# Attention of an eight-core transformer layer: tiles taken two at a time on TensorE, prompt groups ahead of sample groups, and the small jobs in PSUM bank 7 placed anew

## The chip, the cores and the metric

The kernel runs on the eight cores of one Trainium2 chip, the same program on each. Every core takes one sample sequence (1024 tokens) and two prompt sequences (256 tokens each), so 1536 tokens, with shared weights and no traffic between the cores. The metric is the device time in microseconds of the slowest core. Before the change the median of three runs is 768.44 us (765.54 to 782.89).

## The reference

One layer of a diffusion backbone. What matters here is attention: six heads, each with two query-key halves of 64 dimensions and a value of 128, and a difference of two softmaxes.

```
s = jnp.einsum('bhqcd,bhkcd->bhcqk', qblk, k).astype(jnp.float32) * scale
p = jax.nn.softmax(s, axis=-1)
a = p[:, :, 0] - lam * p[:, :, 1]
return jnp.einsum('bhqk,bhkd->bhqd', a.astype(v.dtype), v)
...
o = rmsnorm(o, subg) * (1.0 - lam_init)
mix = jnp.concatenate([fourier_mix(xf), o], axis=-1) @ w_out
x = x + gate1 * mix
```

Sample queries see 1024 own keys and 512 cached ones; prompt queries see the 256 keys of their own sequence. Before attention come the first modulation, the projections, the normalisation and rotation of queries and keys, and the Fourier mixing. Behind it come the output projection, a second normalisation and the gated feed-forward part.

## The kernel before, in words

Each engine has its program written out by hand, and semaphores join them. Attention is cut into 18 groups: for each head a sample group of queries 0 to 511, a prompt group (both prompts, 512 queries) and, at the end, a sample group of queries 512 to 1023. A sample group has 12 key tiles of 128 keys, a prompt group 2, so there are 156 tiles.

For one tile, `scores` (L707, L708) makes two 64-row products of 512 columns, one for each half, into a pair of PSUM banks; there are two pairs, (0,1) and (2,3), used in turn. ScalarE takes the exponential of the pair in one instruction of 1024 columns (L1018) into a ring of eight buffers. `weighted_values` (L728) multiplies the result with the values: eight products of 129 columns into banks 4 to 6, the sums of the softmax in the last column. `scores(t)` waits until the exponential of tile t-2 is done (`e_ok`).

At the end of a group VectorE copies banks 4 to 6 out (`evict`, L1221 to L1227), combines the two halves (`combine`, L1233 to L1238), and GpSimd squares them (L1475). Later VectorE sums the squares (L1244, L1247), ScalarE makes the reciprocal root (L987, L989), VectorE scales (L1252, L1254), TensorE transposes (`transposes`, L685), and VectorE writes the result into the mixing input (`to_mix`, L1259). Banks 4 to 6 exist once, so the first value products of a group wait for the copies of the last (`o_ev`).

PSUM bank 7 is the only one left, and all other jobs of this stage visit it one after the other. These visitors are 16 quarters of the modulation (`ada_quarter`, L658, evicted at L1264, their weights loaded by GpSimd's queue at L1451), the transpositions of the groups, the output projection of the prompt block (`out_proj`, L668, eight units of 3 + 3 + 2 products of 512 columns, evicted by `residual`, L1275) and a sum of squares over the new residual (L677). `bank7_free` makes each visitor wait for the eviction of the one before.

The order is set by tables that Python computes: `av_at` gives the value products of a step, `ada_step`, `tr_step`, `op_parts` and `ss_parts` the steps of the visitors, `fin_order` the order of all VectorE work and `pool_order` that of GpSimd. Within an engine nothing overtakes: what waits holds all behind it.

Of the kernel before, what the change touches and what calls it, by code (L numbers as in the profile page):

```python
# [24 lines left out]
def build_nc():  # L25
# [31 lines left out]
    with es:  # L57
# [107 lines left out]
        wa1 = [carve(R0 + o_, [128, 8, 256], BF16) for o_ in (113024, 117120, 104736, 108832)]  # L165
# [127 lines left out]
        for hh in range(H):  # L293
            groups.append(("s", hh, 0))
            groups.append(("p", hh, 1024))
# [8 lines left out]
        NA = len(aun)  # L304
        pairs = [(0, 1), (2, 3)]

        av_at = []
        end_step = [0] * NG
        u_next = 0
        while u_next < NA:  # L310
            t = len(av_at)
            here = []
            while u_next < NA and u_next <= t - 2 and len(here) < (2 if t - u_next > 2 else 1):
                gi, ti, first, last = aun[u_next]
                if first and gi > 0 and t < end_step[gi - 1] + 2:
                    break
                if last:
                    end_step[gi] = t
                here.append(u_next)
                u_next += 1  # L320
            assert u_next >= min(t, NA) - NE + 2
            av_at.append(here)
        NSTEP = len(av_at)
        LN_AFTER, TR_AFTER = 8, 11
        ln_at = [min(end_step[g] + LN_AFTER, NA - 1) for g in range(NG)]

        no_av = [t for t in range(3, NSTEP) if len(av_at[t]) == 0]
        two_av = [t for t in range(3, NSTEP) if len(av_at[t]) == 2]
        p_last = [g for g in range(NG) if groups[g][0] == "p"][-1]
        q0_last = [g for g in range(NG) if groups[g][2] == 0][-1]  # L330
        ada_step = sorted(no_av[:9] + ln_at[:2] + ln_at[2:9:2] + [ln_at[7]])[:16]
        assert len(set(ada_step)) == 16
        taken = list(ada_step)
        tr_step = [0] * NG
        for g in range(p_last + 1):
            t = end_step[g] + TR_AFTER
            while t in two_av or any(abs(t - u) < 2 for u in taken):
                t += 1
            tr_step[g] = t
            taken.append(t)  # L340
        op_parts = []
        g, t = p_last + 1, tr_step[p_last] + 2
        while g < NG - 1 or len(op_parts) < 9:
            if t in two_av:
# [1314 lines left out]
```

## Time and profile before

| what | value |
|---|---|
| median of three runs | 768.44 us |
| profiled execution, its own time | 766.26 us |
| its span, core 0 | 765.2 us |
| spans of the eight cores | 760.0 to 765.2 us |
| PE busy | 691.3 us (90%) |
| DVE busy | 382.6 us (50%) |
| ACT busy | 357.0 us (47%) |
| POOL busy | 128.5 us (17%) |
| exponentials of the scores, L1018 | 156, from 196.5 to 378.9 us |
| granted TensorE clock, core 0 | 0.975 |

PE is TensorE, DVE VectorE, ACT ScalarE, POOL GpSimd. The busy shares are means over stages with different limits. Attention lies between the first scores at 194.9 us and the output projection of the sample blocks, which starts at 384.25 us. The profiled execution took 1.1 us more than its span, and it stands 2.2 us under the median.

### The profile page before, as it was taken

The numbers are of one execution on the slowest core, as the hardware profiler recorded it, in microseconds if no ns is written. First come the engines' busy times: TensorE is split into PE (matmuls) and PEld (weight loads), VectorE is DVE, ScalarE is ACT, GpSimd is POOL, SyncE is SP. The second block draws the span as 40 slices with busy tenths as digits, with TensorE's granted clock in tenths as the row PEclk, the third lists the DMA queues.
The fourth block names the chain that finished last, engine by engine and source line by source line (L and its number), as shares of the span: only waits on it lengthen the run. The fifth ranks groups of instructions, "written<-read, shape, count | busy, mean of one in ns | idle before, by whom it ended". The sixth has DMA issues, their size and how long they took to land.

```text
span 765.2 us, 13221 instructions; the slowest of 8 cores (760.0 to 765.2 us)
## 1 busy us (share of the span) xinstructions
PE 691.3 (90%) x4522; PEld 343.6 (45%) x4522; DVE 382.6 (50%) x682; ACT 357.0 (47%) x466; POOL 128.5 (17%) x178
## 2 busy tenths in 40 slices
PE   1339799999798998999799999999999999999998
PEld 0124354454465665555444444444444444444443
DVE  0342836566357767444676755555555555211111
ACT  2327546556888899888825533333233333000000
POOL 6001225356222213010013001110011000000000
PEclk9859999999989999999999999999999999999999
DMA  8999813812595619600009903322333122311111
GB/s 236 158 203 211 171 44 60 202 48 92 88 157 93 111 27 177 128 3 1 1 2 159 158 1 55 51 38 52 55 56 56 34 43 39 82 66 55 53 59 55
DMA packets 29600, 64.64 MB, mean 84 GB/s; under 512 B 5344, under 2 KB 12896, under 8 KB 28384
## 3 DMA queue, kind: packets, MB, share of 16 engines
q0 software_dynamic: 20640, 50.34, 37.2%
q1 hardware_dynamic: 8896, 13.46, 5.2%
q8 instruction: 39, 0.64, 0.4%
q14 instruction: 25, 0.20, 0.1%
HBM read 93.15 MB, written 9.44 MB: 134 GB/s over the span
## 4 chain that ended last, share of the span: by engine, by line
PE 75%; DVE 9%; DMA 5%; issue 5%; ACT 4%; POOL 1%; DVEq 0%; another core or an unknown queue 0%; ACTq 0%; POOLq 0%
PE ps_all L864 15%; PE ps_all L815 14%; PE ps_all L826 14%; PE ps_all L510 8%; PE ps_all L728 7%; DMA arena<-w_ada 5%; PE ps_all L707 4%; PE ps_all L612 3%; ACT arena L1018 2%; PE ps_all L775 2%; PE ps_all L668 2%; DVE arena L1290 2%; PE ps_all L610 1%; DVE arena L1238 1%; PE ps_all L519 1%
## 5 line engine op out<-in xcount | busy, mean ns | idle before, releaser
L1018 ACT ACTIVATE arena<-ps_all 128x1024 bf16<-128x1024 f32 x156 | 151.2, 1026 | 20.1 <-PE ps_all L708 19.5
L864 PE MATMUL ps_all<-arena 128*128 128x512 bf16 x528 | 114.1, 379 | 0.0
L826 PE MATMUL ps_all<-arena 128*128 128x512 bf16 x504 | 112.4, 379 | 0.8 <-DVE arena L1361 0.8
L815 PE MATMUL ps_all<-arena 128*128 128x512 bf16 x504 | 112.4, 379 | 0.7 <-DVE arena L1303 0.7
L728 PE MATMUL ps_all<-arena 128*128 128x129 bf16 x1248 | 97.3, 223 | 2.7 <-issue 1.4
L728 PEld LDWEIGHTS ps_all<-arena 128*128 128x128 bf16 x1248 | 72.2, 98 | 35.3 <-issue 34.5
L510 PE MATMUL ps_all<-arena 128*128 128x512 bf16 x336 | 82.6, 391 | 5.1 <-DVE arena L1124 3.8
L864 PEld LDWEIGHTS ps_all<-arena 128*128 128x128 bf16 x528 | 51.6, 98 | 62.4 <-issue 0.3
L826 PEld LDWEIGHTS ps_all<-arena 128*128 128x128 bf16 x504 | 49.3, 98 | 60.5 <-issue 1.2
L815 PEld LDWEIGHTS ps_all<-arena 128*128 128x128 bf16 x504 | 49.3, 98 | 60.4 <-issue 1.2
L1071 ACT ACTIVATE arena<-arena 128x1536 f32<-128x1536 f32 (+1 forms) x22 | 31.3, 1424 | 84.4 <-DVE arena L1364 75.6
L707 PE MATMUL ps_all<-arena 64*128 64x512 bf16 (+1 forms) x168 | 60.9, 374 | 6.8 <-ACT arena L1018 5.6
L1375 DVE SCALAR_TENSOR_TENSOR arena<-ps_all,mods,arena 128x512 f32<-128x512 f32 x24 | 18.0, 751 | 93.6 <-PE ps_all L864 93.6
L708 PE MATMUL ps_all<-arena 64*128 64x512 bf16 (+1 forms) x168 | 61.4, 377 | 0.0
L1368 DVE TENSOR_TENSOR arena<-arena,ps_all 128x512 bf16<-128x512 f32 x63 | 39.6, 683 | 37.2 <-ACT arena L1071 37.2
L1357 DVE SCALAR_TENSOR_TENSOR arena<-ps_all,vec,arena 128x1023 f32<-128x1023 f32 x22 | 28.2, 1282 | 58.6 <-ACT arena L1068 55.9
L510 PEld LDWEIGHTS ps_all<-arena 128*128 128x128 bf16 x336 | 33.2, 100 | 46.1 <-issue 11.8
L1063 ACT ACTIVATE arena<-ps_all,vec 128x1024 f32<-128x1024 f32 x22 | 26.5, 1203 | 48.5 <-PE ps_all L815 48.5
L1160 DVE SCALAR_TENSOR_TENSOR arena<-ps_all,vec,arena 128x512 f32<-128x512 f32 (+1 forms) x36 | 26.9, 748 | 29.0 <-ACT arena L934 27.5
L1481 POOL DMA_DIRECT2D arena<-w_gate x19 | 10.4, 547 | 161.8 <-PE ps_all L826 153.4
L925 ACT ACTIVATE arena<-ps_all 128x512 bf16<-128x512 f32 x36 | 21.5, 597 | 33.6 <-PE ps_all L510 33.1
L1475 POOL TENSOR_TENSOR arena<-arena 128x512 f32<-128x512 f32 x18 | 19.0, 1056 | 106.2 <-DVE arena L1238 106.2
(155 smaller groups left out, 802.0 us busy)
## 6 DMA issues: line engine op xcount, KB each, us to landing
arena<-w_ada POOLq DMA_DIRECT2D x24, 512.0 KB, 8.2
arena<-xT POOLq DMA_DIRECT2D x3, 2048.0 KB, 12.3
yT<-arena SPq DMA_DIRECT2D x24, 256.0 KB, 2.1
arena<-w_gate POOLq DMA_DIRECT2D x22, 256.0 KB, 3.9
arena<-w_up POOLq DMA_DIRECT2D x22, 256.0 KB, 4.6
arena<-w_down POOLq DMA_DIRECT2D x8, 704.0 KB, 7.9
arena<-xT POOLq DMA_DIRECT2D x8, 512.0 KB, 34.6
arena<-w_in POOLq DMA_DIRECT2D x3, 1024.0 KB, 36.9
```

What stands on the lines that cost most here:

```text
L510: ins = h.matmul(bank(pj_banks[u % 4]), win_slots[g][:, k, mc * 128:(mc + 1) * 128], hT[:, k, b * 512:(b + 1) * 512], start=(k == 0), stop ...
L707: h.matmul(bank(pr[0], n, c0), kt[0:64, :], q[0:64, :], start=True, stop=True)
L708: ins = h.matmul(bank(pr[1], n, c0), kt[64:128, :], q[64:128, :], start=True, stop=True)
L728: ins = h.matmul(o_region(r), E[:, r // 4, qb * 128:(qb + 1) * 128], v_tile(g, ti, qb), start=first and r % 3 == 0, stop=last, skip_group_ ...
L815: ins = h.matmul(bank(ffn_bank(f, b)), wg(f)[:, k, :], hT[:, k, b * 512:(b + 1) * 512], start=(k == 0), stop=(k == 7))
L826: ins = h.matmul(bank(ffn_bank(f, 3 + b)), wu(f)[:, k, :], hT[:, k, b * 512:(b + 1) * 512], start=(k == 0), stop=(k == 7))
L864: ins = h.matmul(bank(down_bank(j)), wd[d_][:, f, :], uT[:, f, b * 512:(b + 1) * 512], start=(f == 0), stop=(f == NFC - 1))
L1018: h.activation(out=E.rearrange("p c n -> p (c n)"), in_=ps_all[:, pr[0] * 512: pr[0] * 512 + 1024], func=AF.Exp, scale=0.125).then_inc(e_o ...
L1071: h.activation(out=t1[:, 0:cols], in_=t1[:, 0:cols], func=AF.Silu).then_inc(si_ok, 1)
L1160: h.scalar_tensor_tensor(out=dst, in0=src_, scalar=gcol, in1=ln_r[v % 2], op0=ALU.mult, op1=ALU.mult).then_inc(qn_ok, 1)
L1357: h.scalar_tensor_tensor(out=t1[:, 1:1024], in0=gs[:, 0:1023], scalar=w0, in1=t1[:, 1:1024], op0=ALU.mult, op1=ALU.add).then_inc(cv_ok, 1)
L1368: h.tensor_tensor(out=uT[:, f, b * 512:(b + 1) * 512], in0=t1[:, b * 512:(b + 1) * 512], in1=bank(ffn_bank(f, 3 + b)), op=ALU.mult).then_i ...
```

## The change

TensorE now goes in double steps. Double step p makes the scores of tiles 2p and 2p+1 in a row, and then the value products of tiles 2p-2 and 2p-1. A visitor of bank 7 has a place (p, 0), between scores and value products, or (p, 1), behind the value products. In each head the prompt group now comes first, so that every group has an even number of tiles and ends with a double step. All places are given anew: the transpositions of the first groups five double steps behind their group's end, the others and the modulation quarters by hand, and an output projection unit in three successive double steps from 43 to 66. The orders of VectorE and GpSimd follow from the new places. GpSimd issues two of the four first weight loads of the modulation sooner, into other slots.

```diff
         for hh in range(H):
+            groups.append(("p", hh, 1024))
             groups.append(("s", hh, 0))
-            groups.append(("p", hh, 1024))
...
-        av_at = []
...
+        p_end = [max(u for u in range(NA) if aun[u][0] == g) // 2 + 1 for g in range(NG)]
...
+        handover = set(p + 1 for p in p_end)
+        ln_at = [min(2 * p_end[g] + 8, NA - 1) for g in range(NG)]
+
+        def slot(p):
+
+            return (p, 0 if p in handover else 1)
+
+        ada_at = [slot(p) for p in (5, 8, 9, 10, 14, 15, 16, 18, 21, 22, 23, 25, 28, 29, 30, 32)]
+        tr_at = [slot(p_end[g] + 5) for g in range(q0_last)] + [(49, 0), (55, 0), (61, 0), (67, 0), (73, 0), (78, 1)]
+        op_at = [[(p, 1 if p == first and first != 43 else slot(p)[1]) for p in (first, first + 1, first + 2)]
+                 for first in (43, 46, 49, 52, 55, 58, 61, 64)]
+        ss_at = [(69, 1), (70, 1), (71, 1)]
...
+        def done(at):
+
+            return at[0] + (0.9 if at[1] else 0.4)
...
+        def combine_key(g):
+
+            return p_end[g] + (1.57 if p_end[g] + 1 in p_end else 0.6)
+
+        fin_order = sorted([(p_end[g] + 0.55, "ev", g) for g in range(NG)]
+                           + [(combine_key(g), "w", g) for g in range(NG)]
+                           + [(p_end[g] + 3.3, "ss", g) for g in range(NG - 1)]
+                           + [(p_end[g] + 4.75, "on", g) for g in range(NG - 1)]
+                           + [(done(tr_at[g]), "mix", g) for g in range(NG - 1)]
+                           + [(done(ada_at[n]), "ada", n) for n in range(16)]
+                           + [(done(ada_at[15]) + 0.05, "g2", 0)]
+                           + [(done(op_at[j][2]), "x1", j) for j in range(8)]
+                           + [(ss_at[2][0] + 1.7 + 0.8 * k, "h2", k) for k in range(8)])
...
+            for p in range(NP + 1):
+                if p < NP:
+                    scores(2 * p)
+                    scores(2 * p + 1)
+                visitors((p, 0))
+                if p > 0:
+                    weighted_values(2 * p - 2)
+                    weighted_values(2 * p - 1)
+                visitors((p, 1))
...
             h.wait_ge(qk_ok, 24)
+            load_wa1(0)
+            load_wa1(1)
```

The groups' last double steps (`p_end`) are 1, 7, 8, 14, 15, 21, 22, 28, 29, 35, 36, 42, 48, 54, 60, 66, 72 and 78. The first place where the order moves is TensorE's own, in a stretch without visitors. Before, with L707 and L708 the scores and L728 the value products of one tile:

```order
L707 MATMUL ps_all<-arena 128x512 [waits e_ok]
L708 MATMUL ps_all<-arena 128x512
L728 MATMUL ps_all<-arena 128x129 [waits e_ok]
L728 MATMUL ps_all<-arena 128x129 x7
L707 MATMUL ps_all<-arena 128x512 [waits e_ok]
```

Now, with L681, L682 and L702 for the same lines, and L642 (a part of the output projection) and L659 (the transposition) for L668 and L685, at the end of double step 48 and the start of 49, where a sample group has ended:

```order
L702 MATMUL ps_all<-arena 128x129 x7
L642 MATMUL ps_all<-arena 128x512 x2
L681 MATMUL ps_all<-arena 128x512 [waits e_ok]
L682 MATMUL ps_all<-arena 128x512
L681 MATMUL ps_all<-arena 128x512 [waits e_ok]
L682 MATMUL ps_all<-arena 128x512
L659 MATMUL ps_all<-cbf,arena 128x128 [waits f_on,x1_ok]
L659 MATMUL ps_all<-cbf,arena 128x128 x3
L702 MATMUL ps_all<-arena 128x129 [waits e_ok,o_ev]
```

Two scores stand in a row, each behind a wait for an exponential. The transposition stands ahead of the value products and waits for `x1_ok`, the eviction of the projection unit that ended one double step before.

The second place is VectorE at the end of a group in the stretch of the output projection. Before, with L1221 to L1227 the copies and the reciprocal, L1275 the residual that frees bank 7, and L1233 to L1238 the combination:

```order
L1221 COPY arena<-ps_all 128x387 [waits o_mm]
L1223 COPY arena<-ps_all 128x387 [waits o_mm]
L1225 COPY arena<-ps_all 128x258 [waits av_mm]
L1227 RECIPROCAL arena<-arena 128x8 [waits o_ev]
L1275 SCALAR_TENSOR_TENSOR arena<-ps_all,mods,arena 128x512 [waits op_mm]
L1233 SCALAR_TENSOR_TENSOR arena<-arena,lam_t 128x4 [waits f_rz]
```

Now, with L1200 to L1206, L1212 to L1217, L1254 and L1238 for the copies, the combination, the residual and the write into the mixing input:

```order
L1200 COPY arena<-ps_all 128x387 [waits o_mm]
L1202 COPY arena<-ps_all 128x387 [waits o_mm]
L1204 COPY arena<-ps_all 128x258 [waits av_mm]
L1206 RECIPROCAL arena<-arena 128x8 [waits o_ev]
L1212 SCALAR_TENSOR_TENSOR arena<-arena,lam_t 128x4 [waits f_rz]
L1214 TENSOR_TENSOR arena<-arena 128x4
L1217 SCALAR_TENSOR_TENSOR arena<-arena 128x128 [waits f_rho]
L1217 SCALAR_TENSOR_TENSOR arena<-arena 128x128 x3
L1254 SCALAR_TENSOR_TENSOR arena<-ps_all,mods,arena 128x512 [waits op_mm]
L1238 TENSOR_SCALAR arena<-ps_all,lam_t 128x512 [waits f_tr]
```

The residual has moved behind the combination. This order stands at the ends of the groups in double steps 48, 54, 60 and 66.

## Rows read from the trace of the kernel before

**Rows 1.** Groups by line, whole span: line, engine, shapes, count | busy, mean ns | idle before.

```profile
L1018 ACT ACTIVATE arena<-ps_all 128x1024 bf16<-128x1024 f32 x156 | 151.2, 1026 | 20.1 <-PE ps_all L708 19.5
```

**Rows 2.** Timeline of PE, a plain stretch: start, duration, engine, line, tile, count.

```profile
200.78 0.39 PE L707 MATMUL ps_all<-arena 64*128 64x512 bf16 x1
...
201.10 0.63 PE L728 MATMUL ps_all<-arena 128*128 128x129 bf16 x8
201.66 0.39 PE L707 MATMUL ps_all<-arena 64*128 64x512 bf16 x1
```

**Rows 3.** Timeline of PE and ACT, sixteen value products in a row.

```profile
230.92 0.39 PE L707 MATMUL ps_all<-arena 64*128 64x512 bf16 x1
231.46 1.02 ACT L1018 ACTIVATE arena<-ps_all 128x1024 bf16<-128x1024 f32 x1 [0.32 <-PE ps_all L708]
232.55 1.08 PE L728 MATMUL ps_all<-arena 128*128 128x129 bf16 x16
233.56 0.39 PE L707 MATMUL ps_all<-arena 64*128 64x512 bf16 x1
```

**Rows 4.** Timelines of ACT and PE, where PE waits for an exponential.

```profile
251.44 3.77 ACT L1018 ACTIVATE arena<-ps_all 128x1024 bf16<-128x1024 f32 x4 [0.75 <-PE ps_all L708]
252.61 0.37 PE L707 MATMUL ps_all<-arena 64*128 64x512 bf16 x1 [0.16 <-ACT arena L1018]
```

**Rows 5.** Timeline of PE, visitors of bank 7 between value products and scores.

```profile
220.43 0.54 PE L658 MATMUL ps_all<-sT,arena 128*128 128x2 bf16 x16
220.90 0.39 PE L707 MATMUL ps_all<-arena 64*128 64x512 bf16 x1
...
344.08 0.81 PE L668 MATMUL ps_all<-arena 128*128 128x512 bf16 x3
344.83 0.39 PE L707 MATMUL ps_all<-arena 64*128 64x512 bf16 x1
...
353.06 0.39 PE L685 MATMUL ps_all<-cbf,arena 128*128 128x128 bf16 x4
353.38 0.39 PE L707 MATMUL ps_all<-arena 64*128 64x512 bf16 x1
```

**Rows 6.** Timeline of ACT, other work ahead of an exponential.

```profile
350.02 0.29 ACT L987 ACTIVATE arena<-arena,epsc 128x4 f32<-128x4 f32 x1
350.54 0.63 ACT L1010 ACTIVATE arena<-arena 128x512 bf16<-128x512 f32 x1
351.08 1.00 ACT L1018 ACTIVATE arena<-ps_all 128x1024 bf16<-128x1024 f32 x1
```

**Rows 7.** Timelines of DVE and PE, a group's end with a bank-7 eviction behind it.

```profile
338.30 0.56 DVE L1221 COPY arena<-ps_all 128x387 f32<-128x387 f32 x1 [0.20 <-issue]
341.45 0.75 DVE L1259 TENSOR_SCALAR arena<-ps_all,lam_t 128x512 bf16<-128x512 f32 x1
342.56 0.81 PE L668 MATMUL ps_all<-arena 128*128 128x512 bf16 x3 [1.09 <-DVE arena L1259]
```

**Rows 8.** Timeline of PE and DVE, last value products of groups 11 and 16, and the tail.

```profile
296.10 1.54 PE L728 MATMUL ps_all<-arena 128*128 128x129 bf16 x16 [0.75 <-ACT arena L1018]
368.44 0.63 PE L728 MATMUL ps_all<-arena 128*128 128x129 bf16 x8
368.89 0.56 DVE L1221 COPY arena<-ps_all 128x387 f32<-128x387 f32 x1 [2.93 <-PE ps_all L728]
383.58 0.38 PE L685 MATMUL ps_all<-cbf,arena 128*128 128x128 bf16 x4 [3.98 <-DVE arena L1254]
```

**Rows 9.** L1018 on core 4: durations in ns, first and last start.

```profile
L1018 ACT ACTIVATE arena<-ps_all x156: 1006/1024/1080, 195.0 to 373.3; 128x1024 bf16<-128x1024 f32 x156
```

**Rows 10.** A pause of PE on core 0, and stretches with busy times and granted clock.

```profile
210.35 0.47 PE L728 MATMUL ps_all<-arena 128*128 128x129 bf16 x4 [1.39 <-issue]
...
210.00:220.00 10.00, 9.65 (x101) 5.85 (x101) 6.43 (x23) 6.70 (x7) 3.19 (x4) 0.66 1.03 157
380.00:390.00 10.00, 6.42 (x31) 2.99 (x32) 9.12 (x22) 0.00 (x0) 0.21 (x1) 0.83 0.01 2
```

More of the change, by code:

```diff
@@ L304, in build_nc @@
         NA = len(aun)
+        NP = NA // 2
         pairs = [(0, 1), (2, 3)]
-        av_at = []
[L308 to L344, printed above, removed]
-                t += 1
-            elif g < NG - 1 and t >= end_step[g] + TR_AFTER:
-                tr_step[g] = t
-                g, t = g + 1, t + 2
-            elif len(op_parts) < 9:
-                parts = [u for u in range(t, t + 5) if u not in two_av][:3]
-                op_parts.append(parts)
-                t = parts[2] + (4 if len(op_parts) == 8 else 2)
-            else:
-                t += 1
@@ L355, in build_nc @@
-        op_parts, ss_parts = op_parts[:8], op_parts[8]
+        p_end = [max(u for u in range(NA) if aun[u][0] == g) // 2 + 1 for g in range(NG)]
+        p_last = max(g for g in range(NG) if groups[g][0] == "p")
+        q0_last = max(g for g in range(NG) if groups[g][2] == 0)
+        handover = set(p + 1 for p in p_end)
[3 more added lines that the diff above has]
+        ada_at = [slot(p) for p in (5, 8, 9, 10, 14, 15, 16, 18, 21, 22, 23, 25, 28, 29, 30, 32)]
@@ L381, in k_tile @@
+        pool_order = sorted([(combine_key(g) + 0.9, "sq", g) for g in range(NG)]
+                            + [(done(ada_at[n - 4]) + 0.02, "wa", n) for n in range(4, 16)]
+                            + [(done(ada_at[15]) + 0.02, "wout", 0)]
+                            + [(p_end[p_last] + 1 + f, "gux", f) for f in range(NX)])
         def k_tile(g, ti, p_):
@@ L747, in early_up, with visitors @@
                 ins.then_inc(ux_mm, 1)
[L749 to L763 removed]
+            def visitors(at):
+                if at in tr_at:
+                    transposes(tr_at.index(at))
+                if at in ada_at:
+                    ada_quarter(ada_at.index(at))
+                for j in range(8):
+                    if at in op_at[j]:
+                        out_proj(j, op_at[j].index(at))
+                if at in ss_at:
+                    sumsq2_all(ss_at.index(at))
+            for p in range(NP + 1):
[7 more added lines that the diff above has]
+                visitors((p, 1))
             def sumsq2(i, m):
@@ L1459, in pool_program @@
             h.wait_ge(kc_ok, 6)
-            for n in range(4):
-                load_wa1(n)
+            load_wa1(2)
+            load_wa1(3)
             for key, what, n in pool_order:
```

43 lines of the change are left out of this document (7 added, 36 removed).

## The prediction

> **What bounds the kernel now.** I read the groups by line first. The exponentials, L1018, are 156 of 1026 ns [rows 1], and between 196.5 and 378.9 us they leave little room. TensorE is as full as ScalarE in this stage, so I went to the timelines. In a plain stretch scores start every 0.88 us: 0.32 us from scores to value products and 0.56 us for eight of these [rows 2]. Back to back, four exponentials take 3.77 us, so one every (3.77 - 1.02)/3 = 0.92 us [rows 4]. Both engines are full, and a visitor of bank 7 on TensorE or other work on ScalarE adds its whole length. Behind attention the chain is VectorE's: TensorE waits 3.98 us for it before the transposition at 383.58 us [rows 8].
>
> **The prices, from rows.** Sixteen value products in a row take 1.01 us until the next scores, against 1.12 us for two times eight, and from scores to an exponential on an idle ScalarE go 0.54 us [rows 3]. From the start of an exponential to the start of the scores that it releases go 252.61 - 251.44 = 1.17 us [rows 4]. A visitor starts 0.46 us after its eight value products, whose full length is 0.56, so it costs its length to the next scores less 0.10: a modulation quarter 0.47 - 0.10 = 0.37 us, three projection products 0.75 - 0.10 = 0.65 (two of them 0.43), a transposition 0.32 - 0.10 = 0.22 [rows 5]. On ScalarE a group's root adds 0.52 us and a square of the residual 0.54 [rows 6]. No row shows two scores of 512 columns in a row. They can't take less than one (0.32) nor more than two (0.64). I take 0.53, but the sum hardly uses it, as follows.
>
> **Part 1: the double step.** Call a(p) the start of its first scores and d(p) that of its second. The second waits for the exponential of tile 2p-1, and the value products of 2p-2 and 2p-1 are queued behind it although one of them could run. That exponential started at a(p-1) + 0.54 + 0.92, so d(p) = a(p-1) + 0.54 + 0.92 + 1.17 = a(p-1) + 2.63. Then a(p+1) = d(p) + 0.32 + 1.01 = a(p-1) + 3.97. So a plain double step takes **1.99 us**, though TensorE has only 0.53 + 1.01 = 1.54 us to do and ScalarE 1.83. Before, two steps take 1.77 to 1.83. What is gained on TensorE is lost again in the wait ahead of the value products. The gain comes back where visitors stand: those before added their whole length, now about half of it, as long as TensorE is not the longer chain.
>
> A row shows what underlies this: scores behind value products cost 0.56 + 0.32, and eight more value products only 0.45 more [rows 2, 3]. "Mode switching requires drain" (the Trainium skill, TensorEngine Tiling (Array Packing), Tiling Modes) says that going from 64-row to 128-row tiles empties the engine, and half as many switches would by it make the kernel faster. By that rule, the trace agrees that a switch costs; what it is worth depends on who waits.
>
> **Part 2: double steps 0 to 42.** I walk with these prices. The first group ends near 199.4 us; double steps 2 to 7 take 12.5. Of the four turns of seven double steps with modulation quarters the first takes 16.5 us, the others 16.75: 13.9 plain, 0.75 for half of the quarters, 0.75 for roots and transpositions, and some 1.3 because a quarter at (15,0), (22,0), (29,0) waits for the eviction of the one before, which VectorE makes only after the three copies. The seven without quarters take 15.2. The last value products of group 11 start at 199.4 + 12.5 + 16.5 + 3 x 16.75 + 15.2 = 293.8, against 296.10 plus about 1.0, so 297.1, in the profile [rows 8]. But core 0 lost 4.1 us there: its exponentials span 182.4 us, those of core 4 178.3 [rows 9], and its rows show a pause of 1.39 us, then a clock of 0.66 [rows 10]. I assume that one core loses this again, and count 98.9 us against 102.2 - 4.1 = 98.1: **+0.8 us**. The DMA is no bound: a weight load now has seven double steps (14 us) or more.
>
> **Part 3: double steps 43 to 72.** Here is the price that decides. Let A be the start of the last eight value products of double step 48. TensorE follows with two projection products, so a(49) = A + 0.99 and d(49) = A + 1.51. The transposition (49,0) is then due at A + 1.83, but waits for the residual, which VectorE has behind three copies and the combination. In the profile the same queue stands once: first copy at 338.30, the bank-7 eviction behind the combination at 341.45, TensorE goes on at 342.56, 4.26 us after the copy [rows 7]. The copy starts 0.45 us after A (368.44 to 368.89) [rows 8]. So the transposition runs at A + 4.71, **2.9 us late**, and the value products, the projection and the next scores are queued behind it. The walk goes on: value products A + 5.05, a(50) = A + 6.71, a(51) = 8.91, d(51) = 9.86 (a square on ScalarE), a(52) = 11.63, a(53) = 13.83, d(53) = 14.81 (a root), a(54) = 16.80, last products A + 17.9. Without the wait it is A + 15.05. The turns 48 to 54, 54 to 60 and 60 to 66 take 17.9 each, 42 to 48 takes 14.9 (nothing waits at 43), and 66 to 72, with fewer visitors, 17.15. Sum 85.8 us. The profile has 368.44 - 297.1 = 71.3 for the same tiles [rows 8]: **+14.5 us**. Of this 4 x 2.9 = 11.6 are the four waits, 2.9 the slower double steps.
>
> **Part 4: the tail.** From the last value products of group 16 to the transposition are 383.58 - 368.44 = 15.1 us of VectorE work [rows 8], and the same work stands there in the same order after the change. Its last six double steps take 12 to 14 us, so they are covered: **0**. The new places of GpSimd's squares and loads are covered too. If the squares came late, the root on ScalarE would hold the exponentials, up to 1 us a group.
>
> **Sum.** 766.3 + 0.8 + 14.5 + 0 = 781.6, **782 us**. This is against the profiled execution, 2.2 us under the median of 768.4.
>
> **Rivals.**
> - *The switches decide (faster).* Two steps cost TensorE 1.76 us before and 1.54 now, and 78 x 0.22 = 17 us fall away: 749 us. For it: TensorE is 90% busy. Against it: ScalarE needs 1.83 for two, and the waits of part 1. It decides from where the release takes less than 0.85 us, not 1.17, since then the next scores come before ScalarE runs dry. The Trainium skill's rule on mode switches, named above, is its ground. Chance 0.10.
> - *The residual does not hold the transposition* (the queue is shorter than I read it, or ScalarE has work left for the time): only the slower double steps count, 766.3 + 0.8 + 2.9 = 770 us. Against it is rows 7. Chance 0.25.
> - *The clock falls in the four waits.* TensorE is idle for 2.9 us each time. After 1.39 us the clock was 0.66 over ten us once, on one core, and after 3.98 us it was 0.83 [rows 8, 10]. Each fall costs 0.17 to 0.34 of ten us, so 1.7 to 3.4: 789 to 796 us. Chance 0.20.
> - That the diff does not do what it says is ruled out by the order on both engines.
>
> My forecast has 0.45.
>
> **Numbers.** Predicted 782 us, range 768 to 796: from the rival without waits to the four falls of the clock. About 2% (15 us) is what a measurement of this kernel can tell from no change, so the line lies at 784. The forecast straddles it, a bit more below than above, if one counts against runs near 766. Faster by over 2%: 0.09. Within 2%: 0.46, from the rival at 770, most of the forecast. Slower by over 2%: 0.45, from the clock's rival and the rest of the forecast.
>
> **What would show it.** Exponentials in plain double steps alternate between about 1.8 and 2.15 us for two, 1.99 in the mean, with ScalarE idle 0.1 to 0.3 us ahead of the even ones. Value products come in sixteens, 1.01 us to the next scores. The transpositions at the starts of double steps 49, 55, 61 and 67 show about 2.9 us of idle TensorE, released by the residual. From the first scores to the last value products of group 11 it takes about 99 us, from there to those of group 16 about 86, and the tail stays at 15. The prediction is wrong if plain double steps take 1.83 or less, or if these four transpositions wait under 1 us.

## The result, and the profile after

The changed kernel takes 788.32 us in the median (788.03 to 790.88), the kernel before 766.99 us beside it. The ratio is **1.0311, with an interval of 1.0288 to 1.0333**: slower by 3.1%. Times in this document are medians of all executions, and each ratio counts the fast ones alone, against the kernel before as it ran beside (medians 764.65 to 766.99 us). The forecast was 782 us with a range of 768 to 796. The time lies in the range, between the forecast and the rival of the falling clock (789 to 796).

The cores of the changed kernel first (each line: span and mean granted clock), then its page: engines, the slices of PE and of the clock, and the exponentials, whose line is now L997.

```profile
core 4: 780.5 us, clock 0.974
core 5: 789.8 us, clock 0.976
```

```profile
span 789.8 us, 13221 instructions; the slowest of 8 cores (780.5 to 789.8 us)
PE 693.5 (88%) x4522; PEld 349.5 (44%) x4522; DVE 385.0 (49%) x682; ACT 357.6 (45%) x466; POOL 128.2 (16%) x178
PE   1349799998887979878689999999999999999998
PEclk9999999999999899998999999999999999999999
L997 ACT ACTIVATE arena<-ps_all 128x1024 bf16<-128x1024 f32 x156 | 151.9, 1022 | 43.4 <-PE ps_all L682 42.0
```

The exponentials take what they took [rows 1], but ScalarE stands idle ahead of them for 43.4 us in place of 20.1. The additional time is in the attention stage alone. This table, made from the starts of instructions, gives for each stage the least of the eight cores of the profiled execution, in us. "Early" goes from the first scores to the last value products of group 11 (tile 83), "late" from there to those of group 16 (tile 143), "tail" to that group's transposition.

| kernel | early | late | tail | time, median | ratio |
|---|---|---|---|---|---|
| before | 94.8 | 74.4 | 15.1 | 767.0 | 1 |
| changed | 101.7 | 88.2 | 15.3 | 788.3 | 1.0311 |
| e2_residual_ahead | 101.7 | 86.0 | 15.3 | 787.3 | 1.0263 |
| e3_interleaved | 101.6 | 86.6 | 15.8 | 787.9 | 1.0268 |
| e4_prompt_first | 105.5 | 76.5 | 12.6 | 775.0 | 1.0106 |
| e8_no_idle | 101.6 | 85.1 | 15.3 | 784.9 | 1.0232 |
| e10_combination_behind | 101.7 | 78.9 | 15.3 | 777.4 | 1.0168 |
| e12_all_three | 99.4 | 79.0 | 15.3 | 772.5 | 1.0100 |
| e13_all_three_interleaved | 96.6 | 76.6 | 15.3 | 768.2 | 1.0044 |
| b1_combination_later | 91.9 | 73.0 | 14.9 | 759.7 | 0.9935 |
| b3_tail_residuals_first | 91.6 | 72.9 | 11.6 | 756.2 | 0.9892 |

So 6.9 us were lost early, 13.8 late, 0.2 in the tail, and 0.8 behind it on most cores (383.4 against 382.6 us, where a fall of the clock now stands in the output projection, on core 4 at 405.8 us). The slowest core, 5, lost more than this table shows: its early stage took 106.2 us and its late one 90.8. Both have to do with the clock, see the late loss and the last section.

**The late loss.** Timelines of the changed kernel, core 4, at the start of double step 49, PE and then DVE (the columns are start, duration, engine, line, tile, count, and in brackets the idle time before and what ended it):

```profile
309.27 0.37 PE L681 MATMUL ps_all<-arena 64*128 64x512 bf16 x1
312.34 0.38 PE L659 MATMUL ps_all<-cbf,arena 128*128 128x128 bf16 x4 [2.68 <-DVE arena L1254]
312.57 1.07 PE L702 MATMUL ps_all<-arena 128*128 128x129 bf16 x16
313.94 1.44 PE L642 MATMUL ps_all<-arena 128*128 128x512 bf16 x3 [0.30 <-DVE arena L1238]
...
308.29 0.56 DVE L1200 COPY arena<-ps_all 128x387 f32<-128x387 f32 x1 [3.68 <-PE ps_all L702]
310.39 1.14 DVE L1217 SCALAR_TENSOR_TENSOR arena<-arena 128x128 f32<-128x128 f32 x4
311.44 0.75 DVE L1254 SCALAR_TENSOR_TENSOR arena<-ps_all,mods,arena 128x512 f32<-128x512 f32 x1
```

This is the picture that the forecast drew from [rows 7]: the transposition (L659) waits for the residual (L1254), which stands behind the copies and the combination (L1217). The last eight value products of double step 48 start at A = 307.85, so it runs at A + 4.49; the forecast had A + 4.71. Three projection products then take 1.44 us, where they took 0.81 in [rows 5]. The view of stretches shows why (borders, length, busy times by engine, then the granted clock):

```profile
308.00:312.00 4.00, 1.61 (x15) 0.62 (x12) 3.47 (x11) 3.06 (x4) 0.33 (x1) 1.00 0.00 0
312.00:316.00 4.00, 3.36 (x27) 1.57 (x27) 1.70 (x4) 0.00 (x0) 0.71 (x1) 0.71 0.00 0
316.00:320.00 4.00, 4.00 (x42) 2.70 (x41) 0.00 (x0) 3.62 (x5) 0.00 (x0) 0.87 0.00 0
```

TensorE was busy for 1.61 of four us, and behind that the granted clock is 0.71 and 0.87, a mixture of its levels of 2.4 and 1.2 GHz. The lower level lasts 3.4 us each time on core 4, which has five such falls between 313.6 and 409.2 us: three beside the first three of the four waits, none beside the fourth, one in the tail and one in the output projection. Cores 0, 2 and 6 look the same in the late stage, with 10.2 us at the lower level, and need 88.2 to 88.5 us for it. Cores 1, 3, 5 and 7 have a fall beside each of the four waits, 17.0 to 20.4 us in all, and need 90.1 to 90.8. The kernel before has no fall on any core between 220 us and the tail.

**The early loss.** Timelines of the changed kernel, core 4. First a modulation quarter (L632) that waits for the eviction of the one before (L1243), which VectorE makes behind the combinations of two groups; then a pair of scores that waits for ScalarE, where the root of a group (L966) stands ahead of the exponential and waits for VectorE's sum of squares (L1226):

```profile
218.02 0.54 PE L632 MATMUL ps_all<-sT,arena 128*128 128x2 bf16 x16 [1.34 <-DVE mods L1243]
...
215.80 1.88 DVE L1217 SCALAR_TENSOR_TENSOR arena<-arena 128x128 f32<-128x128 f32 x4
217.61 0.15 DVE L1243 TENSOR_TENSOR mods<-ps_all,vec 128x4 f32<-128x4 f32 x1
...
286.59 0.30 ACT L966 ACTIVATE arena<-arena,epsc 128x4 f32<-128x4 f32 x1 [0.99 <-DVE arena L1226]
287.12 1.94 ACT L997 ACTIVATE arena<-ps_all 128x1024 bf16<-128x1024 f32 x2
...
288.29 0.37 PE L681 MATMUL ps_all<-arena 64*128 64x512 bf16 x1 [1.80 <-ACT arena L997]
```

Over the whole stage (195 to 397 us, groups by line, core 4) TensorE's idle time ahead of scores is now

```profile
L681 PE MATMUL ps_all<-arena 64*128 64x512 bf16 (+1 forms) x164 | 56.3, 374 | 25.3 <-ACT arena L997 23.6 <-issue 0.6
```

of which 23.6 us wait for an exponential. In the kernel before this was 5.6 us on the same core, in its line for the first scores (L707):

```profile
L707 PE MATMUL ps_all<-arena 64*128 64x512 bf16 (+1 forms) x166 | 59.0, 367 | 7.5 <-ACT arena L1018 5.6 <-issue 0.9
```

**The plain double step.** Where nothing disturbs (core 5), value products come in sixteens, 2.00, 1.97 and 2.07 us apart. The forecast had 1.99.

```profile
285.15 1.08 PE L702 MATMUL ps_all<-arena 128*128 128x129 bf16 x16
287.15 1.15 PE L702 MATMUL ps_all<-arena 128*128 128x129 bf16 x16
289.12 1.08 PE L702 MATMUL ps_all<-arena 128*128 128x129 bf16 x16
291.19 1.02 PE L702 MATMUL ps_all<-arena 128*128 128x129 bf16 x15
```

### The profile page after: what moved, and what is told of

It is laid out like the page before. It is cut to its first block, busy times and chain, and to the rows that moved or that the text cites. A ratio compares the mean times of both kernels' runs of the same rounds, so it can differ in the third digit from the quotient of the medians.

```text
span 789.8 us, 13221 instructions; the slowest of 8 cores (780.5 to 789.8 us)
## 1 busy us (share of the span) xinstructions
PE 693.5 (88%) x4522; PEld 349.5 (44%) x4522; DVE 385.0 (49%) x682; ACT 357.6 (45%) x466; POOL 128.2 (16%) x178
## 4 chain that ended last, share of the span: by engine, by line
PE 69%; DVE 11%; issue 7%; ACT 6%; DMA 5%; POOL 1%; DVEq 0%; ACTq 0%; POOLq 0%
PE ps_all L843 14%; PE ps_all L794 13%; PE ps_all L805 13%; PE ps_all L484 7%; PE ps_all L702 6%; DMA arena<-w_ada 5%; ACT arena L997 4%; PE ps_all L681 3%; PE ps_all L586 3%; DVE arena L1217 2%; PE ps_all L754 2%; DVE arena L1269 2%; PE ps_all L584 1%; PE ps_all L642 1%; DVE arena L1202 1%
## 5 line engine op out<-in xcount | busy, mean ns | idle before, releaser
L997 ACT ACTIVATE arena<-ps_all 128x1024 bf16<-128x1024 f32 x156 | 151.9, 1022 | 43.4 <-PE ps_all L682 42.0
L702 PE MATMUL ps_all<-arena 128*128 128x129 bf16 x1248 | 92.0, 230 | 0.5 <-issue 0.4
L702 PEld LDWEIGHTS ps_all<-arena 128*128 128x128 bf16 x1248 | 78.0, 103 | 21.0 <-issue 20.0
L843 PEld LDWEIGHTS ps_all<-arena 128*128 128x128 bf16 x528 | 51.6, 98 | 62.4 <-issue 0.3
L681 PE MATMUL ps_all<-arena 64*128 64x512 bf16 (+1 forms) x168 | 58.4, 383 | 23.5 <-ACT arena L997 21.3
L805 PEld LDWEIGHTS ps_all<-arena 128*128 128x128 bf16 x504 | 49.2, 98 | 60.5 <-issue 1.2
L794 PEld LDWEIGHTS ps_all<-arena 128*128 128x128 bf16 x504 | 49.2, 98 | 60.4 <-issue 1.2
L682 PE MATMUL ps_all<-arena 64*128 64x512 bf16 (+1 forms) x168 | 59.2, 388 | 2.5 <-issue 2.5
L484 PEld LDWEIGHTS ps_all<-arena 128*128 128x128 bf16 x336 | 33.0, 100 | 45.0 <-issue 10.4
L681 PEld LDWEIGHTS ps_all<-arena 64*128 64x128 bf16 x168 | 13.8, 94 | 59.8 <-issue 55.3
## 6 DMA issues: line engine op xcount, KB each, us to landing
arena<-xT POOLq DMA_DIRECT2D x3, 2048.0 KB, 11.2
```

The lines of the kernel that those rows point to most:

```text
L484: ins = h.matmul(bank(pj_banks[u % 4]), win_slots[g][:, k, mc * 128:(mc + 1) * 128], hT[:, k, b * 512:(b + 1) * 512], start=(k == 0), stop ...
L681: h.matmul(bank(pr[0], n, c0), kt[0:64, :], q[0:64, :], start=True, stop=True)
L682: ins = h.matmul(bank(pr[1], n, c0), kt[64:128, :], q[64:128, :], start=True, stop=True)
L702: ins = h.matmul(o_region(r), E[:, r // 4, qb * 128:(qb + 1) * 128], v_tile(g, ti, qb), start=first and r % 3 == 0, stop=last, skip_group_ ...
L794: ins = h.matmul(bank(ffn_bank(f, b)), wg(f)[:, k, :], hT[:, k, b * 512:(b + 1) * 512], start=(k == 0), stop=(k == 7))
L805: ins = h.matmul(bank(ffn_bank(f, 3 + b)), wu(f)[:, k, :], hT[:, k, b * 512:(b + 1) * 512], start=(k == 0), stop=(k == 7))
```

## The experiments

My theory after the result: the late loss is the four waits at the ends of groups and the clock's fall behind each, the early loss the misplaced quarters, the rest the double step itself. The rivals: that a wait taken away moves on to the next thing in VectorE's order; that switches between scores and value products decide; that the order of the groups does it.

**1. The residual ahead of the copies** (e2_residual_ahead).

```
-  [(done(op_at[j][2]), "x1", j) for j in range(8)]
+  [(done(op_at[j][2]) if op_at[j][2][0] not in p_end
+    else op_at[j][2][0] + 0.54, "x1", j) for j in range(8)]
```

> The changed kernel, but where a projection unit ends in the double step in which a group ends (48, 54, 60, 66) VectorE makes its residual ahead of the three copies, not behind the combination. Theory (the residual holds the transposition, 4 x 2.9 us, and the idle engine lets the clock fall four times at about 1.2 us each): about 16 us of the 21 to 24 go, a little comes back because the copies start 1.5 us later: 772 to 775 us, and the turns of six double steps go from 19.0 to about 15.3 us. Rival (the waits are covered, the slower double steps make the loss): at most 4 us less, 784 to 788 us.

787.29 us, ratio 1.0263 [1.0241, 1.0284]: a miss for my number, as only 1.0 us (medians) to 3.7 us (ratios) are gone. The timelines (PE, DVE, core 4) show that the wait moved:

```profile
311.70 0.38 PE L659 MATMUL ps_all<-cbf,arena 128*128 128x128 bf16 x4 [0.24 <-DVE arena L1254]
315.72 0.81 PE L642 MATMUL ps_all<-arena 128*128 128x512 bf16 x3 [2.01 <-DVE arena L1238]
...
313.56 1.14 DVE L1217 SCALAR_TENSOR_TENSOR arena<-arena 128x128 f32<-128x128 f32 x4
314.62 0.74 DVE L1238 TENSOR_SCALAR arena<-ps_all,lam_t 128x512 bf16<-128x512 f32 x1
```

The transposition waits 0.24 us in place of 2.68, but now the projection behind it waits 2.01 us for the write into the mixing input (L1238), which stands behind the same copies and combination. It is not the residual that costs, but the combination ahead of anything that TensorE needs.

**2. Scores interleaved with value products** (e3_interleaved). Twice as many switches between them, all else as changed.

```
 scores(2 * p)
-scores(2 * p + 1)
 visitors((p, 0))
 weighted_values(2 * p - 2)
+scores(2 * p + 1)
 weighted_values(2 * p - 1)
```

> The changed kernel with TensorE's order inside a double step changed alone: scores 2p, value products 2p-2, scores 2p+1, value products 2p-1; all visitors stay. Theory (in pairs the second scores wait for an exponential and hold both value products, 1.99 us a plain double step against 1.83 when interleaved): some 4 to 6 us are won in plain double steps, and about as much is lost at the 17 group ends, where the first value products now come one score earlier and wait for the copies: 784 to 792 us. Rival (the switches between 64-row and 128-row tiles decide, 0.22 us for each pair): 78 x 0.22 = 17 us slower, 805 us.

787.89 us, ratio 1.0268 [1.0245, 1.0291]. Switches do not decide: twice as many leave the kernel where it was by the medians, and 3 us faster by the ratios. Of these, about 2 stand behind the tail (381.2 against 383.4 us in the median of the cores), where the falls of the clock lie otherwise. The four waits are still in, and cover what the loop alone is worth; see 7.

**3. The prompt groups lead, nothing else** (e4_prompt_first), made in the kernel before.

```
-groups.append(("s", hh, 0))
 groups.append(("p", hh, 1024))
+groups.append(("s", hh, 0))
```

> The kernel before with one part of the change alone: in each head the prompt group comes ahead of the sample group; the single steps and the planner that places the visitors stay. Theory: the order of the groups is worth nothing by itself, 767 us within 3. Rival (prompt groups first make handovers collide): 772 us or more.

774.99 us, ratio 1.0106 [1.0078, 1.0133], outside my 767 within 3. The new order costs 8 us here, but in good part for a reason that the changed kernel doesn't have. The planner of the kernel before now puts the first quarter at the fourth step, where its weights are not there yet (core 4):

```profile
206.58 0.57 PE L658 MATMUL ps_all<-sT,arena 128*128 128x2 bf16 x16 [5.55 <-DMA arena<-w_ada]
```

The early stage takes 105.5 us against 94.8. The late stage, which has no such load in it, takes 76.5 against 74.4. The change places its first quarter at double step 5, and on core 4 no quarter waits for a load. So this run tells what a group order does to a planner, not what it does by itself; that stays open.

**4. TensorE kept busy through the four waits** (e8_no_idle): ten additional pairs of scores into the same banks at double steps 49, 55, 61 and 67.

```
+if p in (49, 55, 61, 67):
+    repeat_scores(2 * p + 1, 10)
 scores(2 * p + 1)
```

> The changed kernel; in double steps 49, 55, 61 and 67 TensorE repeats the second scores ten times (2.1 us of its time, same result) where it would otherwise wait for the residual. Theory (the clock falls because TensorE is idle 2.9 us there; each fall costs 1.1 to 1.4 us): the granted clock stays at full in these four places, turns of 17.9 in place of 19.0 us, 783 to 784 us. Rival (the falls have another cause): turns and time as in the changed kernel, 788 us.

784.85 us, ratio 1.0232 [1.021, 1.0255]: faster with more work, by 3.5 us (medians) or 6 (ratios), a little slower than the 783 to 784 expected. On core 4 this program runs 8.6 us later (A = 316.44), so the transposition starts at A + 4.49, exactly as without the repeated scores. The wait for the residual is as long as before, only filled, and the clock stays at its upper level behind it:

```profile
320.93 0.38 PE L659 MATMUL ps_all<-cbf,arena 128*128 128x128 bf16 x4 [0.52 <-DVE arena L1265]
...
320.00:324.00 4.00, 3.14 (x34) 1.64 (x31) 2.29 (x5) 1.16 (x2) 1.04 (x1) 1.00 0.00 0
324.00:328.00 4.00, 3.39 (x40) 2.21 (x39) 0.00 (x0) 4.00 (x5) 0.00 (x0) 1.00 0.01 4
```

No core has a fall in the late stage now. It takes 85.1 us in place of 88.2 in the least, and 85.2 in place of 88.2 on core 4, where three falls are gone: 1.0 us for each. On core 5 four are gone, one of them of 6.8 us, and the stage takes 85.6 us in place of 90.8.

**5. The combination behind the write into the mixing input** (e10_combination_behind), with the residual ahead, at the ends of four groups.

```
-return p_end[g] + (1.57 if p_end[g] + 1 in p_end else 0.6)
+return p_end[g] + (1.57 if p_end[g] + 1 in p_end
+                   else 1.45 if p_end[g] in (48, 54, 60, 66) else 0.6)
```

> The changed kernel with two things moved at the ends of the groups 5 to 8 (double steps 48, 54, 60 and 66): on VectorE the addition of the residual stands ahead of the copies, and the combination with its reciprocal stands behind the last write into the mixing input (to_mix). My theory, that in the four late turns the whole chain of copies, combination, residual and to_mix stands between the last value products of a group and the first part of the next projection unit: that chain loses about 2.1 us of VectorE (copies at 311.47 to the combination's end at 313.56 in the run with the residual alone ahead), so the first projection part waits under 1 us, the clock does not fall, the turns are 16.3 to 17.0 us in place of 18.9 to 19.3, and the kernel takes 776 to 780 us. The rival, that the wait moves on to the next thing behind it (as it did when only the residual was moved), now the squares and the sum of squares that come later: turns stay near 18.5 us or above and the time at 785 us or more.

777.38 us, ratio 1.0168 [1.0153, 1.0182]: the expected time. The late turns fall from 18.9 to 19.3 us to 16.4, 16.4 and 16.8. On core 4 the two waits are 0.24 and 0.43 us:

```profile
315.64 0.38 PE L659 MATMUL ps_all<-cbf,arena 128*128 128x128 bf16 x4 [0.24 <-DVE arena L1254]
318.07 0.81 PE L642 MATMUL ps_all<-arena 128*128 128x512 bf16 x3 [0.43 <-DVE arena L1238]
318.81 0.39 PE L681 MATMUL ps_all<-arena 64*128 64x512 bf16 x1
319.04 0.38 PE L681 MATMUL ps_all<-arena 64*128 64x512 bf16 x1
319.35 0.86 PE L702 MATMUL ps_all<-arena 128*128 128x129 bf16 x12
```

Two moves in VectorE's order are worth 10.9 us, half of the whole loss. The last three rows also show two scores in a row, 319.35 - 318.81 = 0.54 us for both.

**6. The quarters placed anew as well** (e12_all_three).

```
-(5, 8, 9, 10, 14, 15, 16, 18, 21, 22, 23, 25, 28, 29, 30, 32)
+(5, 7, 9, 10, 14, 16, 17, 18, 21, 23, 24, 25, 28, 30, 31, 32)
-[(done(ada_at[n]), "ada", n) for n in range(16)]
+[(done(ada_at[n]) if ada_at[n][1] else ada_at[n][0] - 1 + 0.56, "ada", n) ...]
```

> The changed kernel with the two moves at the ends of groups 5 to 8, and in the first half with the quarters of the modulation placed on other double steps (5, 7, 9, 10, 14, 16, 17, 18, 21, 23, 24, 25, 28, 30, 31, 32), the eviction of those in the first place of a double step ahead of the combination. My theory: the late part gains as it does with the two moves alone (8 to 12 us), and the early turns lose their waits for the evictions (1.3 us at double step 10, half a us at 15): 2 to 5 us more, 772 to 776 us. The rival, that the early waits come from elsewhere (roots on ScalarE, which wait for the sum of squares): within 1 us of the kernel with the two moves alone. By either, double steps do not come back to the 767 us of the kernel before, since plain double steps and the visitors' cost stay.

772.46 us, ratio 1.01 [1.0086, 1.0115]. Another 4.9 us between the medians of the runs. Two things are new in it, the places and the order of the evictions, and no run took them apart. The early stage is 4.0 us shorter in the median of the eight cores (103.8 to 99.8), and its turns with quarters are 16.2 us in place of 16.8 to 17.3.

**7. The same, interleaved** (e13_all_three_interleaved): the loop of 2 on the tables of 6.

> The kernel with all three moves, and in it the two scores of a double step no longer made in a row: scores, first visitor, value products, scores, value products, second visitor. Nothing else differs. My theory, that what is left over the kernel before (late turns of 16.4 us in place of 14.7 to 15.6, early ones of 16.2) comes from the fixed row of two scores and sixteen value products, of which the second scores wait 0.56 us for an exponential that cannot be released sooner: interleaved, the late turns fall to 15.5 to 16.0 us and the kernel takes 766 to 770 us. The rival, that it comes from the places of the visitors on a grid of double steps (a visitor stands in full behind value products in either loop): the same turns and 771 to 774 us, as it was with the waits still in.

768.16 us, ratio 1.0044 [1.0029, 1.0059]: 4.3 us less than the same kernel with scores in a row. The late turns are 15.9 us in place of 16.4, the early ones 15.9 in place of 16.2. With the waits gone, the pair of scores itself shows its price. In the late stretch (300 to 375 us, core 4, groups by line) the scores of e12_all_three and then of this run:

```profile
L681 PE MATMUL ps_all<-arena 64*128 64x512 bf16 x57 | 20.1, 380 | 6.0 <-ACT arena L997 5.3
```

```profile
L681 PE MATMUL ps_all<-arena 64*128 64x512 bf16 x58 | 22.4, 386 | 1.0 <-ACT arena L999 1.0
```

TensorE waits 5.3 us for exponentials with the scores in a row and 1.0 without, and it is this run, with more switches, that is faster. The 0.4% that remain are the new places and the new order of groups together; no run took them apart.

**8. A third of the projection's products left out** (e7_third_products_out in the changed kernel, e14_all_three_third_out in that of 6).

```
-for k in ((0, 1, 2), (3, 4, 5), (6, 7))[part]:
+for k in ((0, 1, 2), (), (6, 7))[part]:
```

> The changed kernel with the middle three of the eight products of each projection unit left out (this part of the computation is missing, so that its price can be read). Eight units times 0.65 us is 5.2 us less for TensorE. If a visitor costs half of its TensorE time, as the prediction took it, the kernel takes 2.6 us less: 785.7. If TensorE alone set the pace, 5.2 us less: 783.1. If ScalarE's exponentials hid the visitors wholly, no change: 788.3.

787.19 us, ratio 1.0291 [1.0274, 1.0307]: about 1 us less than the changed kernel, where half of 5.2 was expected. The intervals of the two ratios overlap, so it may be nothing.

> The kernel with all three moves, with the middle three of the eight products of each projection unit left out (this part of the computation is missing, so that its price can be read). In this base no wait of three microseconds stands at the ends of groups and the clock does not fall there, so the price isn't covered. Eight times 0.65 us is 5.2 us of TensorE. If a visitor costs half of its TensorE time, as the prediction took it, 2.6 us less than with all three moves: 769.9. If it costs its whole length, 767.3. If ScalarE hid it, 772.5.

775.20 us, ratio 1.0122 [1.0099, 1.0144]: nothing is gained. It may be a little slower than the kernel of 6, but the intervals overlap. The late turns are the same to 0.01 us (16.44, 16.44, 16.79). The group of the scores (300 to 375 us, core 4) shows where the 5.2 us of TensorE went:

```profile
L681 PE MATMUL ps_all<-arena 64*128 64x512 bf16 x57 | 19.4, 379 | 10.5 <-ACT arena L997 10.0
```

They became waiting: 10.0 us for exponentials in place of 5.3 in e12_all_three. These products cost nothing where they stand. The half of the forecast falls with it, and so do my numbers of both runs.

**9. The kernel before, with the combination later** (b1_combination_later): the finding of 1 and 5 carried back.

```
-[(end_step[g] + 0.6, "w", g) for g in range(NG)]
-[(end_step[g] + 5.7, "ss", g) for g in range(NG - 1)]
+[(end_step[g] + 3.3, "w", g) for g in range(NG)]
+[(end_step[g] + 6.2, "ss", g) for g in range(NG - 1)]
-[(end_step[g] + 2.5, "sq", g) for g in range(NG)]
+[(end_step[g] + 4.0, "sq", g) for g in range(NG)]
```

> The kernel before, with VectorE's combination of each group placed 2.7 steps later, and the squares behind it later by as much as they need (1.5 steps on GpSimd, 0.5 on VectorE). My theory: the evictions of the visitors that now stand behind the combination come up to 1.7 us sooner, and what TensorE waits for them shrinks; some 1.2 us at the ends of four to six groups: 760 to 764 us. The rival, that TensorE's waits there are paid back by the exponentials anyway or move to the group's mixing input: 766 to 770 us.

759.71 us, ratio **0.9935** [0.9922, 0.9948], 5 us faster than the kernel before beside it, and a little below the 760 to 764 expected. Over the stage (195 to 376 us, core 4) the exponentials have 11.2 us of idle time ahead of them:

```profile
L1018 ACT ACTIVATE arena<-ps_all 128x1024 bf16<-128x1024 f32 x156 | 150.4, 1026 | 11.2 <-PE ps_all L708 10.2
L658 PE MATMUL ps_all<-sT,arena 128*128 128x2 bf16 x256 | 8.9, 164 | 0.8 <-issue 0.8
```

In the kernel before it was 16.5 us on this core, and its quarters waited 1.6 us for their evictions. They wait for none now.

**10. The tail, in two attempts** (b2_tail_order, b3_tail_residuals_first), on top of 9. In the tail of the kernel before TensorE waits 3.98 us for VectorE [rows 8], and 3.75 us in the run of 9 (core 4). In b2 group 16's combination, squares, sum and scale stand ahead of most second norms:

```
+root_at = ln_at[:NG - 2] + [end_step[NG - 2] + 6, NA - 1]
-(end_step[g] + 3.3, "w", g)
+(end_step[g] + (3.3 if g < NG - 2 else 0.6), "w", g)     # likewise ss, sq, on
-(ss_parts[2] + 3.5 + 1.5 * k, "h2", k)
+(ss_parts[2] + (3.5, 5.1, 7.0, 8.5, 10.0, 14.1, 14.7, 14.8)[k], "h2", k)
```

> The kernel before with the combination later (the run b1), and for the last two groups the other way round: group 16's combination, squares, sum and scale stand ahead of most of the eight second norms (h2) of block 2, its root on ScalarE four exponentials sooner. In the kernel before and in all others TensorE waits 3.7 us there for the scale behind the norms (374.19, released by DVE), and the clock falls on that wait. My theory: the transposition of group 16 runs straight behind the value products, the norms fit beside the projection: 3.5 to 4.5 us less than b1, 755 to 756.5 us. The rival, that the norms then hold the copies and residuals of the last group and the wait only moves to there: 758 to 760 us.

763.47 us, ratio 0.9986 [0.9973, 1.0]: slower than without, worse than the rival had it. The pause ahead of the transposition is gone, and a longer one stands behind 23 products of the output projection (core 4; L1011 squares the residual, for which VectorE comes too late):

```profile
367.35 0.39 PE L686 MATMUL ps_all<-cbf,arena 128*128 128x128 bf16 x4
379.75 0.59 PE L769 MATMUL ps_all<-arena,cbf 128*128 128x512 bf16 x1 [6.38 <-ACT arena L1011]
380.13 3.62 PE L776 MATMUL ps_all<-arena 128*128 128x512 bf16 x8
...
378.14 1.40 DVE L1276 SCALAR_TENSOR_TENSOR arena<-ps_all,mods,arena 128x512 f32<-128x512 f32 x2
```

After it eight products take 3.62 us, at the lower level of the clock; further on in the same run they take 1.89. In b3 the first two residuals are moved ahead of and behind the last group's combination, and the last three second norms between later residuals:

```
+(end_step[NG - 1] + 0.55, "x1", 8), (end_step[NG - 1] + 0.7, "x1", 9)
-for m in range(8):
+for m in range(2, 8):
     residual(8 + m, ...)
+    if m in (3, 4, 5):
+        norm2_chunk(0, m + 2)
```

> The run b2, in which TensorE no longer waits 3.7 us ahead of group 16's transposition but 6.4 us later for the first residuals of the output projection, which VectorE had behind the copies, the combination and the remaining second norms, with one thing more: the first two of these residuals stand ahead of and behind the last group's combination, and the last three second norms between the residuals 3 to 5. My theory, that the wait follows whatever stands in VectorE's order ahead of what TensorE needs next, and that now nothing does: the pauses of 3.7 and 6.4 us and the clock's fall behind them are gone, 755 to 757 us, 1.0 to 1.3 per cent under the kernel before. The rival, that VectorE is simply full here and a wait of some 3 us stays wherever it is put: 759 to 760 us.

756.20 us, ratio **0.9892** [0.9872, 0.9913], the fastest kernel of this study. The squares of the residual still release TensorE, but after 0.22 us, and the clock stays at its upper level (core 4):

```profile
371.95 0.39 PE L687 MATMUL ps_all<-cbf,arena 128*128 128x128 bf16 x4
378.19 0.38 PE L770 MATMUL ps_all<-arena,cbf 128*128 128x512 bf16 x1 [0.22 <-ACT arena L1012]
...
370.00:380.00 10.00, 9.47 (x70) 5.31 (x71) 9.30 (x21) 3.00 (x5) 1.03 (x1) 1.00 0.01 2
```

## Why the prediction came close, and where it was wrong

**The double step alone: right.** 1.99 us was forecast, 2.01 is the mean of three; two scores 0.53, and 0.54 measured. That the pair's second scores wait for an exponential, and so lose what TensorE gains, is shown by 7: interleaved, the same work is 4.3 us faster. The rival of the switches (749 us) falls with 2 and 7. "Mode switching requires drain" (the Trainium skill, TensorEngine Tiling (Array Packing), Tiling Modes) agrees with [rows 2, 3], where eight value products take 0.56 us to the next scores, and eight more in the same row only 0.45, so about 0.1 us for the switch. What would follow from it for this kernel didn't come, since TensorE waits for more than that.

**"About half of it" for a visitor: wrong.** The forecast took half of a visitor's length everywhere. 8 shows that three of eight projection products cost nothing, and 5 shows that the late turns without the waits are still 16.4 to 16.8 us, where the walk had 15.05. Of the 1.4 us more in a turn, up to 0.7 can be the two waits that remain (0.24 and 0.43 us); no run took this apart. So half is no rule: the price is nothing at some places, and as I read the timelines what counts is whether the visitor stands on the chain from exponential to second scores at that moment. My walk followed that chain, but took ScalarE's squares and roots as ready when due. They are not [the root at 286.59 above waits 0.99 us for VectorE].

**Part 2: wrong in its border and in its size.** I took 297.1 us for the last value products of group 11 in the kernel before. The row at 296.10 in [rows 8] belongs to group 12's first tiles; those of group 11 start at 293.9 on core 0. The sum didn't suffer, since the 3.2 us only moved from one part to the other: with the right border the forecast is +4.0 early and +11.3 late, where I wrote +0.8 and +14.5. Measured are +6.9 and +13.8. Early, the turns were forecast 16.5 and three of 16.75 and came out 17.3 and three of 16.8; the turn without quarters 15.2 and 16.4. Of the missing 2.8 us, 0.8 lie in the first turn, where the quarter at double step 10 waited 1.34 us (the forecast counted such waits at double steps 15, 22 and 29, none here), and 1.2 in the turn without quarters, where a root waits for its sum of squares and TensorE then 1.80 us for the exponential (rows above). No run tested the roots by themselves.

**Part 3: the mechanism right, two terms wrong that nearly cancel.** The transposition waits for the residual at all four places, 2.6 to 3.1 us (2.9 was forecast). But four waits are not 11.6 us of time. Without them (5) the late stage is 9.3 us shorter, of which 3.1 are the clock (4), so the waits themselves are worth 6.2. In turn the slower double steps are 79.0 - 74.4 = 4.6 us, where the forecast has 11.3 - 11.6, about nothing, on the right border. That the sum of both came so near is luck. A wait covers other delays that show once it is gone: this is how I read it that 2 took 0.1 us off the early stage and 1.6 off the late one, and 7, the same edit without the waits, 2.8 and 2.4.

**The clock: a rival that happened together with the forecast.** I gave it 0.20 as another case, and 1.7 to 3.4 us per fall of ten us of work. It happened on all cores beside the waits, for about 1.0 us each on core 4 (4). It was cheaper than I had it: I took the mean over ten us, but the lower level lasts 3.4 us there, which is 1.7 us of TensorE's work at half the clock, and some six tenths of that show in the time.

**Part 4: the number right, the path wrong.** 15.3 us in place of 15.1. But I had VectorE's work as the longer chain, with TensorE's last double steps covered at 12 to 14 us. They took 15.3, with a wait of 1.82 us for an exponential and a fall of the clock among them. On core 4 VectorE's scale of group 16 (L1233) is done at 396.66, 14.9 us behind the last value products of the group (381.79), but TensorE is still at the value products of group 17, and the transposition waits for nothing:

```profile
395.10 2.12 PE L702 MATMUL ps_all<-arena 128*128 128x129 bf16 x32
397.06 0.39 PE L659 MATMUL ps_all<-cbf,arena 128*128 128x128 bf16 x4
...
395.97 0.69 DVE L1233 TENSOR_TENSOR arena<-arena 128x512 bf16<-128x512 f32 x1
```

The two chains came out nearly equal, so that the tail stayed is luck. In the kernel before, where VectorE's chain is the longer, 10 takes 3.5 us out of it.

**Sum.** On core 4, forecast against measured: early 98.9 and 101.8, late 85.8 and 88.2, tail 15.1 and 15.3, behind it 382.6 and 383.4. This is 6.3 of the 6.7 us by which 781.6 was too low. One core lost additional time as assumed, core 5 with 4.4 us more than core 4 early, if not at the same place (below). The 2.5 us that it also lost late, with 17.0 us at the lower clock in place of 10.2, stand in no term of the forecast.

The loss of 3.1%, by the ratios along the chain of edits: 1.0311, with the two moves of VectorE 1.0168, with the quarters placed anew 1.0100, interleaved 1.0044.

## What to carry to other kernels

Before an engine's order is changed, list what stands on VectorE between the last thing that TensorE produced and the first thing that it needs next, the whole chain and not the nearest item: moving one item moves the wait (1 and b2), moving all of them took 10.9 us off the changed kernel, 5 off the kernel before (9) and 3.5 more off its tail (b3). Work with slack, here the combination of a finished group, goes behind every eviction that frees a bank. And price a removed piece of work by who waits while it runs: 5.2 us of TensorE's products were worth nothing here.

## What the runs showed of the hardware

- Of 32 pauses of TensorE of 2.6 to 3.1 us in the late stage, four on each core, 28 had 3.4 or 6.8 us at the lower clock beside them, starting between 1.0 us ahead of the pause's end and 1.5 us behind it. The fourth pause of cores 0, 2, 4 and 6, 2.61 us, had none. Filling the pauses with work of no use took every one of these falls away and made the kernel 3.5 us faster by the medians (4).
- What the lower clock costs depends on who bounds the stage: 10.2 us of it cost core 4 3.0 us (88.2 against 85.2), not the 5.1 that TensorE's work alone would lose at half the clock.
- The slowest core of the changed kernel stopped for 2.54 us between the two halves of one pair of scores, with no releaser in the trace, and then ran at the lower clock for 6.8 us. What stopped it stays open. Timeline of PE, core 5:

```profile
253.87 0.39 PE L681 MATMUL ps_all<-arena 64*128 64x512 bf16 x1
256.79 0.37 PE L682 MATMUL ps_all<-arena 64*128 64x512 bf16 x1 [2.54 <-issue]
```
